# Four orders changed around the merge gates of a triple-attention layer: splits, first sum, root and transposes

### What does this kernel compute?

```python
def second_block(x, ...):
    for l in range(DEPTH):                       # two layers
        h = rmsnorm(x, attn_norm[l])
        q_a, kv_a, g_a, q_b, k_b, v_b, uv_c = jnp.split(h @ w_in[l], IN_OFFSETS, axis=-1)
        o_a = nsa_attention(...)                 # first branch, 512 wide
        o_b = diff_attention(...)                # second branch, 512 wide
        o_c = chunked_sgu(uv_c, ...)             # third: "gated unit", gelu, rmsnorm(v), causal product
        gates = jax.nn.sigmoid(h @ w_merge[l] + b_merge[l]).reshape(B, S, 3, D)
        mixed = (gates[:, :, 0] * (o_a @ w_branch_a[l])
                 + gates[:, :, 1] * (o_b @ w_branch_b[l])
                 + gates[:, :, 2] * (o_c @ w_branch_c[l]))
        x = x + mixed @ w_out[l]
        ...                                      # rmsnorm and SwiGLU, then the next layer
```

### What does the change do?

It has four parts, all in both layers. (1) ScalarE splits the next unit ahead of the tanh of a gate, no longer behind it, and the first of these splits stands ahead of the squares of the gated unit. (2) VectorE takes the first gate sum (m0, tb 0) out ahead of `dve_ob(1)`. (3) The root and norm of the gated unit follow the sum (m1, tb 0), no longer precede it. (4) The first branch's rows are turned during block m4, no longer m5, on all three engines. Only program order changes; every instruction stays.

```diff
@@ tensor: pe @@
-                    if z == 5:
+                    if z == 4:
                         self.pe_oT(e, "a", 0, self.oa)
                     f.go(e, 1, 4, 6)
-                    if z == 5:
+                    if z == 4:
                         self.pe_oT(e, "a", 1, self.oa)
                     f.go(e, 1, 6)
@@ scalar: act @@
                     e.activation(self.zv[:, tb, :], self.zv[:, tb, :], AF.Gelu_apprx_tanh).then_inc(*mark("zvg", l, tb))
+                hi_after(e, f"{tag}.m0.0")
                 for tb in range(2):
...
-                        if (z, tb) == (5, 1):
+                        if (z, tb) == (4, 1):
                             self.act_oT(e, "a", 0, self.oT0)
                             self.act_oT(e, "a", 1, self.oT0)
+                        if (z, tb) != (0, 0):
+                            hi_after(e, f"{tag}.m{z}.{tb}")
                         e.wait_ge(*at("gT", l, z, tb))
                         e.activation(gs, gs, AF.Tanh, scale=0.5).then_inc(*mark("gate", l, z, tb))
-                        hi_after(e, f"{tag}.m{z}.{tb}")
@@ vector: dve @@
                 lo_after(e, f"{tag}.v.1")
+                self.dve_g(e, 0, 0)
                 self.dve_ob(e, 1)
                 for z in range(6):
                     for tb in range(2):
...
-                        if (z, tb) == (5, 1):
+                        if (z, tb) == (4, 1):
                             self.dve_oT(e, "a", 0, self.oT0)
                             self.dve_oT(e, "a", 1, self.oT0)
-                        self.dve_g(e, z, tb)
+                        if (z, tb) != (0, 0):
+                            self.dve_g(e, z, tb)
+                        if (z, tb) == (1, 0):
+                            self.dve_zv(e)
                         if (z, tb) == (2, 0):
                             self.dve_z(e, 0)
                             self.dve_z(e, 1)
                         lo_after(e, f"{tag}.m{z}.{tb}")
-                        if (z, tb) == (0, 1):
-                            self.dve_zv(e)
```

### What does the profiler show before the change?

How to read it: one execution, slowest core, us unless ns; L and a number is a source line. 1 busy time by engine, 2 the same in 40 slices (tenths; PEclk the granted TensorE clock), 3 DMA queues, 4 the chain that set the end, 5 groups by cost and what they waited for, 6 DMA issues and landing times.

```text
span 2335.8 us, 28884 instructions
## 1 busy us (share of the span) xinstructions
PE 2309.7 (99%) x11387; PEld 1910.6 (82%) x11387; DVE 1797.4 (77%) x2399; ACT 1436.2 (61%) x1985; POOL 7.8 (0%) x17
## 2 busy tenths in 40 slices
PE   9999999899999999999999999999999999999998
PEld 8888889788888888888888887777888877788887
DVE  7755558899989999999998999776755577767554
ACT  6444447677777777777777776554454464545443
POOL 0000000000000000000000000000000000000000
PEclk9999999999999999999999999999999999999999
DMA  8355555599999999999999997545555564455551
GB/s 286 127 198 181 180 180 179 212 344 364 359 363 349 375 356 363 351 377 361 348 363 376 359 362 223 181 153 181 171 192 179 180 222 130 155 195 174 198 181 54
DMA packets 266221, 588.93 MB, mean 252 GB/s; under 512 B 9440, under 2 KB 37360, under 8 KB 265824
## 3 DMA queue, kind: packets, MB, share of 16 engines
q1 hardware_dynamic: 265072, 581.82, 71.1%
q0 software_dynamic: 1008, 5.21, 0.8%
HBM read 585.92 MB, written 1.07 MB: 251 GB/s over the span
## 4 chain that ended last, share of the span: by engine, by line
PE 87%; DVE 9%; ACT 3%; issue 1%; DMA 0%; SPq 0%; DVEq 0%; ACTq 0%
PE ps L106 84%; DVE low_wlo L121 4%; PE ps L109 3%; ACT low_whi L115 1%; DVE s_rot L121 0%; ACT L112 0%; DVE low_nv L127 0%; DVE s_t L121 0%; ACT low_junk L112 0%; ACT s_p L112 0%; DVE s_sm L133 0%; DVE low_hTl L127 0%; DVE ffn_h L121 0%; DVE s_g L127 0%; DMA low_raw<-in_hy_w_in 0%
## 5 line engine op out<-in xcount | busy, mean ns | idle before, releaser
L121 DVE TENSOR_TENSOR low_wlo<-low_raw,low_whi 128x1024 fp32r<-128x1024 f32 (+1 forms) x992 | 1158.2, 1212 | 374.6 <-ACT low_whi L115 373.7
L115 ACT CAST low_whi<-low_raw 128x1024 fp32r<-128x1024 f32 (+1 forms) x992 | 984.6, 1043 | 386.9 <-PE ps L106 383.3
L106 PE MATMUL ps<-low_whi,low_hTh 128*128 128x512 f32 (+2 forms) x1616 | 631.0, 393 | 8.6 <-DVE low_wlo L121 3.6
L106 PE MATMUL ps<-low_whi,low_hTl 128*128 128x512 f32 (+2 forms) x1616 | 615.6, 384 | 0.0
L106 PE MATMUL ps<-low_wlo,low_hTh 128*128 128x512 f32 (+2 forms) x1584 | 605.9, 383 | 0.0
L106 PEld LDWEIGHTS ps<-low_whi,low_hTh 128*128 128x128 f32 x1616 | 304.5, 188 | 66.6 <-DVE s_g L127 3.8
L106 PEld LDWEIGHTS ps<-low_whi,low_hTl 128*128 128x128 f32 x1616 | 304.0, 188 | 60.4
L106 PEld LDWEIGHTS ps<-low_wlo,low_hTh 128*128 128x128 f32 x1584 | 298.8, 189 | 52.7 <-issue 0.5
L106 PE MATMUL ps<-low_whi,ffn_Th 128*128 128x512 f32 x608 | 243.4, 400 | 0.0
L106 PE MATMUL ps<-low_wlo,ffn_Th 128*128 128x512 f32 x608 | 237.2, 390 | 0.0
L106 PE MATMUL ps<-low_whi,ffn_Tl 128*128 128x512 f32 x608 | 194.3, 390 | 0.0
(11 more groups left out here) (359 smaller groups left out, 2318.4 us busy)
## 6 DMA issues: line engine op xcount, KB each, us to landing
low_raw<-in_moe_w_down SPq DMA_DIRECT2D x96, 1024.0 KB, 6.8
low_raw<-in_moe_w_gate SPq DMA_DIRECT2D x95, 1024.0 KB, 7.2
low_raw<-in_moe_w_up SPq DMA_DIRECT2D x94, 1024.0 KB, 6.8
low_raw<-in_w_ffn SPq DMA_DIRECT2D x66, 1024.0 KB, 5.1
low_raw<-in_w_in SPq DMA_DIRECT2D x28, 1024.0 KB, 5.4
low_raw<-in_w_merge SPq DMA_DIRECT2D x24, 1024.0 KB, 5.1
raw<-in_moe_w_up SPq DMA_DIRECT2D x18, 1024.0 KB, 7.0
raw<-in_moe_w_gate SPq DMA_DIRECT2D x17, 1024.0 KB, 7.2
```

The source lines that it names most:

```text
L106: return self.real.matmul(*a, **k) if self.real else WALK
L115: return self.real.copy(*a) if self.real else WALK
L121: return self.real.tensor_tensor(*a) if self.real else WALK
```

### How long did it take before?

| what | value |
|---|---|
| median of three executions | 2337.53 us |
| profiled execution, its own time | 2337.59 us |
| span of its trace | 2335.8 us |
| TensorE matmul busy | 2309.7 us, 99% of the span |
| VectorE busy | 1797.4 us, 77% |
| ScalarE busy | 1436.2 us, 61% |
| granted TensorE clock, mean | 0.998 |
| chain that ended last, by engine | PE 87%, DVE 9%, ACT 3% |
| a long piece of that chain after the gates | 120 matmuls in 27.25 us |
| `dve_g` (s_g<-ps,low_rs,s_brow) | 24 times, median 746 ns |
| tanh of a gate (s_g<-s_g on ACT) | 24 times, median 632 ns |

### What was expected?

The prediction took TensorE to bound the kernel around the gates; 2.4 us of waits per layer, 4.8 us in two, plus extra made 5.4 us. From 2336.5 us unchanged it forecast 2332.2 us, range 2330.5 to 2334.6 us.

### What happened to the run time?

Run time stayed within half a per cent, down by 0.35%.

The changed kernel takes 2329.78 us, median of 7 executions (2327.33 to 2332.76), against 2337.24 us for the kernel before, run beside it (7 executions, 2335.55 to 2338.63). The ratio is 0.9965, with a 95% interval of 0.9956 to 0.9975: about 7.5 us faster, 0.3%.

The account below looks back on a forecast made before the run.

Parts of the forecast that it names:

- TensorE bounds the stretch, so only its waits can be given back: Around the gates TensorE is busy but for short waits: 2.4 us in the second layer, the same waits in the first.
- The forecast that all four would go and none would open: Gates of each layer: all four TensorE waits should go, and the change must not open new ones.
- 2.4 to 3.2 us per layer, 5.4 us in all: Expected gain in the gates of both layers: 4.8 us of idle time plus somewhat more, as matmuls start further apart.
- the forecast range: Predicted time of the whole kernel: 2330.5 to 2334.6 us around 2332.2 us.
- 0.5 us of extra: Second layer, (m0, tb 1) to (m2, tb 0): 2.2 us over the undisturbed pace, 0.5 more than 1.7 us of waits.
- The sum (m1, tb 0) comes late because the root stands ahead of it: Second layer's gates: VectorE takes this sum out only behind root and norm, a 1.5 us wait; moved, near 2028 us.
- only about 1 us sooner: Gates: splits ahead of the tanh bring each low part about 1 us sooner.
- The root, put behind the sum, could delay the next unit's low part and the next sum, and TensorE would wait 2 us there: Strongest way to no gain: m2's second low part and sum (m1, tb 1) late, about 2 us per layer, time 2336.5 us.

### Why was the prediction wrong: the waits were the right ones, their price was set too low?

**What made the kernel faster.** TensorE stood in four short waits in each of the two layers' gates, and all eight are gone. The main cause is ScalarE's order: it no longer stands at a gate's tanh, waiting for VectorE, with the next weight split queued behind it. (In the second layer's gates it had waited so 11 times, 28.7 us in all; in the changed kernel no such wait is left.) With that order alone changed (splits ahead of the tanh, the first ahead of the gated unit's squares) the kernel took 2332.26 us against 2337.88, 5.6 us of the full change's 7.5, and three of the four waits were gone. The longest of them, 1.5 us, goes with other single changes too, as told below; with the root alone moved the two small ones stayed. The changed kernel with only the splits put back was not tried, nor the earlier first sum by itself. The remaining part is the first branch's rows turned one block sooner: alone 2335.52 us, and 0.85 us for each layer in the trace.

**TensorE bounds the stretch, so only its waits can be given back: right.** In each layer the listed idle time was 1.50, 0.53, 0.18 and 0.17 us, 2.4 in all, and the changed kernel has TensorE busy for 36.00 of 36.00 and 40.00 of 40.00 us there. The forecast that all four would go and none would open was right.

**"2.4 to 3.2 us per layer, 5.4 us in all": this term was mis-sized, and it is the step that failed.** It measured 3.7 us for each layer, 7.4 in all, in the traces. (The timed gain, 7.5 us with an interval of 5.8 to 10.3, excludes the 5.4; that the time fell 0.7 us below the forecast range is by itself within its noise.) The prediction saw that a wait costs more than its idle time. It read 0.5 us of extra off a part of the stretch with two waits, and then put the middle of its sum at only 2.7 us a layer. Its own rate on all four waits makes 2.4 + 1.0 = 3.4 us a layer, 2330.7 us in all; this step it didn't take. Single waits, priced by the kernels that removed them:

| wait | listed idle | time that came back, one layer |
|---|---|---|
| gate sum (m1, tb 0), with the root moved alone | 1.50 us | 1.75 us |
| turned rows, moved alone | 0.53 us | 0.85 us |
| low part, as first split moved alone less root moved alone | 0.17 us | 0.45 us |
| gated unit's product and a short hold-up ahead of it without a listed wait, as all splits less the first | 0.18 us | 0.65 us |

The extra is 0.25 to 0.3 us for each of the first three, almost whatever the wait's length, and nearly 0.5 us in the last row, 0.1 of it the hold-up. So four short waits carried 1.3 us that the view of waits doesn't list. TensorE's busy time in the whole trace shows them, 2309.7 us before and 2306.1 after, with the same matmuls. Most of it can be read from a few numbers of the trace: a matmul of 512 columns is shown as busy for 0.39 us (its end is modelled by the profile), while undisturbed ones start 0.227 us apart. Without a wait the difference is hidden by the next matmul; at each wait, 0.39 - 0.227 = 0.16 us of it shows as busy time but is lost. A further 0.11 us goes at the first matmul behind a wait: it is shown at 0.50 us, and the next one starts 0.34 us after it, no longer 0.227. These two make 0.27 us; the rest is a slightly slower pace behind the wait (starts 0.23 to 0.24 us apart). The Trainium skill, page "TensorE: Matmul & The Clock Gate", section "Single matmul latency", gives (398 + N)/2.4 ns for one warm matmul alone, and its section "Back-to-back issue gap" N/2.4 + 2.5 ns as the warm gap between isolated matmuls, besides about 131 ns for each matmul of a sustained stream with weight loads; for N of 512 the two formulas give an estimate of 379 against 216 ns, 0.16 us apart. The trace agrees with that difference (0.16 us), with both figures themselves some 10 ns higher, and not with the 131 ns (227 ns here, and the measured pace is the one that holds for this kernel); the page's bf16 matmuls are not the fp32r ones of this kernel.

**The sum (m1, tb 0) comes late because the root stands ahead of it: true, but not the only cause.** With the root moved alone the kernel took 2333.64 us and the 1.5 us wait was gone. With the splits moved alone, and the root still ahead of the sum, it was gone too. In the changed kernel with the root put back, the time was 2330.7 us against 2329.78, within the spread of the runs, and the length of the gates in the trace was equal to 0.01 us. So the root's place did nothing for the measured time. The forecast had each low part only about 1 us sooner for the splits ahead of the tanh; the three that matter came 2.2 to 4.5 us sooner, and that is why the splits suffice alone. Each of three changes (root's place, order of split and tanh, place of the first split) makes room enough for the 1.5 us wait, the last two with less than 0.2 us to spare. Their single gains sum to more than the whole.

**The root, put behind the sum, could delay the next unit's low part and the next sum, and TensorE would wait 2 us there: did not happen in the changed kernel.** There the root's norm, the low part of m2's second unit and the sum (m1, tb 1) follow the sum (m1, tb 0) on VectorE, and the gated unit's product on TensorE comes at 2034.15 us:

```profile
2026.60 1.42 DVE L127 SCALAR_TENSOR_TENSOR s_zv<-s_zv,s_sm,s_sgn 128x512 f32<-128x512 f32 x2
2027.93 2.35 DVE L121 TENSOR_TENSOR low_wlo<-low_raw,low_whi 128x1024 fp32r<-128x1024 f32 x2
2030.20 0.75 DVE L127 SCALAR_TENSOR_TENSOR s_g<-ps,low_rs,s_brow 128x512 f32<-128x512 f32 x1
...
2034.15 0.59 PE L106 MATMUL ps<-s_zv,s_wsT 128*128 128x256 f32 x2
```

The first half of that low part is ready 2.3 us before TensorE takes the unit (2031.43 us), the sum is out 3.2 us before its bank is wanted (2034.2 us), and the root's norm ends 6.1 us before the product. The fear had a true core: with the root moved and the splits left as they were, TensorE was held up at just that low part, but by 0.18 us. The squares put behind the first split cost nothing either.

**Clock and other stages: no part in it.** The granted clock in the gates was 1.00 in both traces, and of the 7.7 us between the spans only 0.3 came ahead of the gates, less than single executions differ there.

### What carries over to other kernels?

When an engine serves a bounding engine and a side task from one in-order list, put the instruction that feeds the bounding engine ahead of the side task that waits for a third engine; here a tanh of 0.6 us, waited for 11 times, held back splits of 2 us. Price a wait of a pipelined matmul stream start to start, not by its listed idle time: here each wait cost 0.25 to 0.3 us on top, and a hold-up that no list shows 0.1 us more. Where several parts of a change make room for the same wait, their single gains don't add, so run the whole change less one part as well as each part alone.

### What did the runs show of the hardware?

The order of TensorE's work repeats closely: the gates' stretch in the second layer was 62.71 us in two different kernels without waits, and the traces, laid side by side within that stretch, resolved 0.1 us where medians of 6 to 11 executions left intervals of about 0.1% (2.3 us) to either side. Also not expected: the pace behind a wait does not recover at once. After the 1.5 us wait the next 20 starts came 0.235 us apart on average (2035.61 to 2040.31 us), or 0.230 without a short hold-up of 0.1 us among them, where the changed kernel keeps 0.227.
